# Cached keys turned by VectorE in 32x32 squares, with scores on 32x32 tiles

### What is the reference?

```python
def dilated_attention_sample(q, k_new, v_new, cache_k, cache_v, rel_bias):   # q: 8 x 8 x 12 x 64
    kc = jnp.concatenate([cache_k, k_new], axis=1)                           # cache: 8 x 2048 x 12 x 64, f32
    vc = jnp.concatenate([cache_v, v_new], axis=1)
    for w, d in ((128, 1), (512, 4), (2048, 16)):
        j = jnp.arange(w // d + 1)
        idx = n_past + jnp.arange(n_new)[:, None] - j[None, :] * d
        logits = jnp.einsum('bthe,btjhe->bhtj', q, kc[:, idx]) * scale + bias
        ...                                                                  # softmax, times vc[:, idx]
    return merge_branches(outs, lses)
```

### What was edited?

VectorE turns the keys in place, in squares of 32x32, and `kt_sb` and its copies go. There are two key buffers in turn, and the keys of batch b+2 are loaded when the scores of batch b are done. The scores run on 32x32 tiles: four groups of rows by three of columns, each group of rows with its own PSUM bank, 96 products of 320 columns for a batch. They need the queries of each 32 features repeated on all four groups of partitions (`q_rep`, made once by 16 products and four ScalarE copies, and `q_wide`, filled for each batch). Bias and maximum are taken bank by bank. The diff is cut to its core; the lines headed @@ name the place.

```diff
@@ buffers @@
-        k_sb = view(KX, KB, DA)
-        kt_sb = view(KTX, AC, NCACHE)
+        k_buf = [view(KX, KB, DA), view(KTX, KB, DA)]
+        FG = DA // 32
+        q_wide = view(MX, FG, 32)
+        q_rep = view(P, FG, NTOK - SEQ)
@@ sync @@
+            def load_keys(b):
+                par, which = b % 2, slice(b, b + 1)
+                load_low(ck, k_buf[par], which, 0, k_low_in[par][0])
+                load_low(ck, k_buf[par], which, 1, k_low_in[par][1])
+                load_high(ck, k_buf[par], which, k_high_in[par])
+            load_keys(0)
...
-            load_keys(ck, slice(1, 2), 0)
+            sp.wait_ge(proj_done, len(UNITS))
+            load_keys(1)
...
             sp.dma_start(wo_sb, wo_d).then_inc(wo_in, 16)
-            load_keys(ck, slice(2, 3), 1)
+            sp.wait_ge(s_done, 1)
+            load_keys(2)
             for b in range(1, NB - 1):
+                if b < NB - 2:
+                    sp.wait_ge(s_done, b + 1)
+                    load_keys(b + 2)
                 load_values(slice(b, b + 1), b)
-                if b < NB - 2:
-                    load_keys(ck, slice(b + 2, b + 3), b + 1)
@@ scalar @@
-                for n in first_keys(s):
-                    if n % 2 == 1:
-                        act_first_turned(n)
+            act.wait_ge(vec_out, 64)
+            act.wait_ge(qr_done, 1)
+            for g in range(4):
+                ins = nc.scalar.copy(q_rep.rearrange("p (c g) t -> p g c t", g=4)[:, g],
+                                     bank(3 + g, 0, AC * 64).rearrange("p (c t) -> p c t", c=AC))
+            ins.then_inc(qr_ready, 1)
...
-                if more:
-                    act_turned(0, b + 1)
-                    act_turned(1, b + 1)
-                    act_turned(2, b + 1)
@@ vector @@
+            def turn_keys(par, js):
+                part = k_buf[par][:, js, :].rearrange("p j d -> p (j d)")
+                return v_.transpose(part, part)
+            def turn_group(par, group, times):
+                dve.wait_ge(k_low_in[par][group] if group < 2 else k_high_in[par], times * (16 if group < 2 else 64))
+                turn_keys(par, slice(4 * group, min(4 * group + 4, KB))).then_inc(k_ready, 1)
@@ vector, the prompt's loop over s @@
-                for n in first_keys(s):
-                    if n % 2 == 0:
-                        dve_first_turned(n)
+                j = s - LAG
+                if 0 <= j < KB:
+                    if j % 4 == 0:
+                        dve.wait_ge(k_low_in[0][j // 4] if j < 8 else k_high_in[0], 16 if j < 8 else 64)
+                    ins = turn_keys(0, slice(j, j + 1))
+                    if j in (3, 7, KB - 1):
+                        ins.then_inc(k_ready, 1)
@@ queries(cols, own), behind the copies into qbd @@
+                wide = q_wide.rearrange("p (j m h) w -> p j m h w", j=3, m=4)
+                for m in range(4):
+                    ins = v_.tensor_copy(wide[:, :, m, :, 8 * m:8 * m + 8],
+                                         q_rep.rearrange("p (j m h) t -> p j m h t", j=3, m=4)[:, :, m, :, own])
@@ dve_batch(b, par, times, first, more) @@
-                V(v_.tensor_tensor_reduce(prob[0:96, 0:NCACHE], ps[0:96, 0:NCACHE], s_bias[0:96, 0:NCACHE], 1.0, -3e38,
-                                          ALU.add, ALU.max, st[0:96, 12:13]))
...
+                for a in range(4):
+                    ins = v_.tensor_tensor_reduce(blocks[0][:, :, a], bank(a, 0, 32 * KB)[0:96].rearrange("p (j k) -> p j k", k=32),
+                                            blocks[1][:, :, a], 1.0, -3e38, ALU.add, ALU.max, st[0:96, 18 + a:19 + a])
...
                 if not first:
                     mask_output(b - 1)
                 if more:
-                    dve_turned(0, b + 1)
+                    turn_group(1 - par, 0, times)
                 if not first:
                     keep_output(b - 1)
                 if more:
-                    dve_turned(1, b + 1)
-                    dve_turned(2, b + 1)
+                    turn_group(1 - par, 1, times)
...
                 v_.tensor_copy(pt_sb[0:64, KB, :], bank(7, 256, 352)[0:64]).then_inc(st_dve, 1)
+                if more:
+                    turn_group(1 - par, 2, times)
@@ tensor @@
-                for n in first_keys(s):
-                    first_turn(n)
...
+            for g in range(4):
+                for a in range(0, 128, 32):
+                    ins = mm(bank(3 + g, 0, AC * 64)[a:a + 32].rearrange("p (c t) -> p c t", c=AC),
+                             ident[:, 32 * g:32 * g + 32], q_t[:, :, SEQ:NTOK], start=True, stop=True, tile_position=(0, a))
+            ins.then_inc(qr_done, 1)
...
+            def cached_scores(keys):
+                for n in range(FG // 3):
+                    for a in range(4):
+                        for j in range(3):
+                            f, rows = FG // 3 * j + n, slice(32 * a, 32 * a + 32)
+                            ins = mm(bank(a, 0, 32 * KB)[32 * j:32 * j + 32].rearrange("p (j k) -> p j k", k=32),
+                               q_wide[rows, f, :], keys[rows, :, 32 * f:32 * f + 32], start=n == 0, stop=n == FG // 3 - 1,
+                               tile_position=(32 * a, 32 * j))
+                return ins
@@ pe_batch(b, par, first, more) @@
-                pe.wait_ge(kt_dve, b * 9 + 10)
-                pe.wait_ge(kt_act, b * 9 + 10)
-                scores(bank(0), lambda c: kt_sb[:, c, 0:512])
-                scores(bank(1), lambda c: kt_sb[:, c, 512:1024])
-                scores(bank(2, 0, 256), lambda c: kt_sb[:, c, 1024:NCACHE])
-                scores(bank(2, 256, 320), lambda c: k_t[:, c, SEQ:NTOK]).then_inc(s_done, 1)
+                pe.wait_ge(k_ready, b * 3 + 3)
+                scores(bank(4, 0, 64), lambda c: k_t[:, c, SEQ:NTOK])
+                cached_scores(k_buf[par]).then_inc(s_done, 1)
...
-                    keys(0, b + 1)
...
-                    keys(1, b + 1)
-                    keys(2, b + 1)
```

More of the change, by code:

```diff
@@ L122, in layer_kernel @@
         KTX = VX + KB * DA
-        kt_sb = view(KTX, AC, NCACHE)
-        MX = KTX + AC * NCACHE
-        assert MX <= 24576
+        k_buf = [view(KX, KB, DA), view(KTX, KB, DA)]
+        MX = KTX + KB * DA
+        FG = DA // 32
+        q_wide = view(MX, FG, 32)
+        assert MX + FG * 32 <= 24576
         P = 24576
@@ L261, in layer_kernel @@
         rw_in = sem("rw_in")
-        ada_used, ada_late, hot_in, k_high_in, v_in, wo_in = map(
-            sem, ("ada_used", "ada_late", "hot_in", "k_high_in", "v_in", "wo_in"))
-        k_low_in = [sem(f"k_low_in{half}") for half in range(2)]
+        ada_used, ada_late, hot_in, v_in, wo_in = map(sem, ("ada_used", "ada_late", "hot_in", "v_in", "wo_in"))
+        k_low_in = [[sem(f"k_low_in{par}_{half}") for half in range(2)] for par in range(2)]
+        k_high_in = [sem(f"k_high_in{par}") for par in range(2)]
         up_in = [sem(f"up_in{m}") for m in range(KC // 2)]
@@ L282, in layer_kernel @@
             sem, ("ps_done", "pmax_ready", "pexp_ready", "pnorm_ready", "pt_done", "pt_copied", "pv_done", "po_copied"))
-        qbd_ready, kt_done, kt_dve, kt_act, s_done, s_max, s_exp, st_done, st_act, st_dve = map(
-            sem, ("qbd_ready", "kt_done", "kt_dve", "kt_act", "s_done", "s_max", "s_exp", "st_done", "st_act", "st_dve"))
+        qbd_ready, k_ready, qr_done, qr_ready, s_done, s_max, s_exp, st_done, st_act, st_dve = map(
+            sem, ("qbd_ready", "k_ready", "qr_done", "qr_ready", "s_done", "s_max", "s_exp", "st_done", "st_act", "st_dve"))
         v_used, sv_done, om_ready, so_done, so_copied = map(
@@ L340, in layer_kernel @@
         KEYS_FROM = 12
[L342 to L353, removed]
         def used(n):
@@ L400, in _ @@
             sp.wait_ge(*used(len(RING) - SLOTS + 1))
-            load_low(ck, k_sb, slice(0, 1), 0, k_low_in[0])
-            load_low(ck, k_sb, slice(0, 1), 1, k_low_in[1])
-            load_high(ck, k_sb, slice(0, 1), k_high_in)
+            def load_keys(b):
[4 more added lines that the diff above has]
+            load_keys(0)
             sp.wait_ge(*used(len(RING) - SLOTS + 3))
@@ L412, in _ @@
             sp.dma_start(query_sum[0:96], t["query_sum"].rearrange("p (a b) -> p a b", a=3)).then_inc(hot_in, 16)
[L414 to L420, removed]
             def load_values(b, used):
@@ L517, in _ @@
             pool.dma_start(out[6][0].rearrange("b s h e -> (b s) (h e)"), v_nat[0:64, 2, :]).then_inc(out_kv, 16)
-            pool.wait_ge(zn_ready, 1)
-            pool.dma_start(out[4][0, 0], z_nat[0:2, :]).then_inc(out_kv, 16)
-            pool.dma_start(out[7][0].rearrange("b s c -> (b s) c"), z_nat[2:18, :]).then_inc(out_kv, 16)
             pool.wait_ge(ada_late, 1)
@@ L525, in _ @@
                                ada_sb[32 * j:32 * j + 1 + NB, 1:3, :]).then_inc(vec_out, 16)
+            pool.wait_ge(zn_ready, 1)
+            pool.dma_start(out[4][0, 0], z_nat[0:2, :]).then_inc(out_kv, 16)
```

(99 more changed lines are left out.)

### What did one profiled run look like?

One profiled execution on the slowest core, in us unless ns is written; L12 is line 12 of the kernel. 1 busy time (PEld: TensorE's weight loads), 2 busy tenths in 40 slices (PEclk: granted clock), 3 DMA queues, 4 the chain that ended last, 5 costly groups with the idle time before them and its releaser, 6 DMA issues.

```text
span 1425.7 us, 22384 instructions
## 1 busy us (share of the span) xinstructions
PE 1378.0 (97%) x7929; PEld 585.1 (41%) x7930; DVE 519.1 (36%) x1159; ACT 242.8 (17%) x432; POOL 24.3 (2%) x45
## 2 busy tenths in 40 slices
PE   5999999999989999999999999999999999999996
PEld 2655666665453333333333333333333333333332
DVE  2211356554674232333233332323332332323325
ACT  0001334443021111111111111111111111111111
POOL 0000000000030000000000000000000000000000
PEclk9999999999979999999999999999999999999998
DMA  9959457999948999999999988999999999998981
GB/s 361 372 204 350 174 182 304 417 419 379 349 142 319 399 422 418 427 426 424 427 427 426 426 364 371 414 425 427 425 425 425 428 426 425 424 425 322 419 346 37
DMA packets 62917, 524.78 MB, mean 368 GB/s; under 512 B 8732, under 2 KB 10325, under 8 KB 22762
## 3 DMA queue, kind: packets, MB, share of 16 engines
q1 hardware_dynamic: 58896, 517.61, 88.5%
q0 software_dynamic: 2160, 5.96, 1.2%
q10 hardware_dynamic: 1834, 0.84, 0.3%
HBM read 520.92 MB, written 3.46 MB: 368 GB/s over the span
## 4 chain that ended last, share of the span: by engine, by line
PE 81%; DMA 11%; issue 4%; DVE 2%; SPq 1%; ACT 0%; ACTq 0%; DVEq 0%; POOLq 0%
PE ps L1845 29%; PE ps L1925 14%; PE ps L1361 6%; DMA arena<-in_w_up 6%; PE ps L1783 5%; DMA arena<-in_cache_v 4%; PE ps L1737 3%; PE ps L1424 3%; PE ps L1652 3%; PE ps L1837 2%; PE ps L1594 2%; PE ps L1421 2%; PE ps L1741 2%; PE ps L1855 2%; DMA arena<-by_distance 1%
## 5 line engine op out<-in xcount | busy, mean ns | idle before, releaser
L1845 PE MATMUL ps<-arena 128*64 128x512 f32 x2048 | 451.3, 598 | 3.3 <-DMA arena<-in_w_up 3.3
L1845 PEld LDWEIGHTS ps<-arena 128*64 128x64 f32 x2048 | 144.3, 138 | 308.1 <-issue 300.2
L1925 PE MATMUL ps<-arena 128*64 128x512 f32 x1024 | 226.8, 595 | 0.1
L1361 PE MATMUL ps<-arena 128*128 128x128 f32 (+4 forms) x1071 | 151.8, 283 | 19.5 <-DVE arena L784 10.8
L1281 DVE TENSOR_SCALAR arena<-ps 128x512 f32<-128x512 f32 (+1 forms) x35 | 24.2, 691 | 367.6 <-PE ps L1845 306.1
L1361 PEld LDWEIGHTS ps<-arena 128*128 128x128 f32 (+4 forms) x1071 | 116.6, 144 | 82.4 <-issue 48.2
L1925 PEld LDWEIGHTS ps<-arena 128*64 128x64 f32 x1024 | 70.9, 137 | 150.2 <-issue 150.2
L727 ACT ACTIVATE arena<-arena 128x512 f32<-128x512 f32 (+1 forms) x35 | 22.1, 631 | 443.6 <-DVE arena L1281 443.6
L1216 DVE TENSOR_TENSOR arena<-arena,ps 128x512 f32<-128x512 f32 x32 | 22.1, 690 | 192.6 <-PE ps L1774 192.6
L1424 PE MATMUL ps<-arena 128*128 128x320 f32 x288 | 82.8, 439 | 1.9 <-DMA arena<-in_w_in 1.9
L1783 PE MATMUL ps<-arena 64*128 64x512 f32 x288 | 79.7, 637 | 0.0
(11 more groups left out here) (264 smaller groups left out, 979.8 us busy)
## 6 DMA issues: line engine op xcount, KB each, us to landing
arena<-in_w_up SPq DMA_DIRECT2D x128, 2048.0 KB, 15.7
arena<-in_w_down SPq DMA_DIRECT2D x128, 1024.0 KB, 13.5
arena<-in_w_ada SPq DMA_DIRECT2D x12, 2048.0 KB, 17.4
arena<-in_cache_k SPq DMA_DIRECT2D x16, 1536.0 KB, 14.4
arena<-in_cache_v SPq DMA_DIRECT2D x16, 1536.0 KB, 9.6
arena<-in_w_in SPq DMA_DIRECT2D x6, 2048.0 KB, 23.4
arena<-in_cache_k SPq DMA_DIRECT2D x32, 192.0 KB, 12.5
arena<-in_cache_v SPq DMA_DIRECT2D x32, 192.0 KB, 10.5
```

The lines of the kernel that those rows point to most:

```text
L1361: return nc.tensor.transpose(o, i, ident[0:n, 0:n])
L1845: ins = mm(bank(part)[64 * h:64 * h + 64], xe_t[:, 0, at:at + 64], up_w[:, k, FF * part + 512 * h:FF * part + 512 * h + 512], start=False, ...
L1925: ins = mm(bank(3)[64 * h:64 * h + 64], a_t[:, 0, at:at + 64], dn_w[:, kk, 512 * h:512 * h + 512], start=kk == 0, stop=kk == KC - 1)
```

### What were the times without the change?

| | |
|---|---|
| time, median of 3 runs (lowest to highest) | 1432.75 us (1425.68 to 1432.79) |
| the profiled execution: its own time, its span | 1427.61 us, 1425.7 us |
| TensorE busy (matmul) | 1378.0 us, 97% |
| VectorE busy, ScalarE busy | 519.1 us, 242.8 us |
| mean transfer rate over the span | 368 GB/s |
| scores of the cached batches (L1577), first to last start | 213.8 to 346.1 us |

### Faster or slower?

Slower: a run takes 2.1% more time than it did.

| | before | after |
|---|---|---|
| time, median | 1430.24 us (4 runs, 1425.68 to 1432.79) | 1458.16 us (4 runs, 1456.25 to 1460.98) |
| ratio, 95% interval | | 1.0206, 1.0183 to 1.0229 |
| profiled execution: own time, span | 1427.61 us, 1425.7 us | 1458.65 us, 1456.9 us |
| first scores end to last scores end | 218.5 to 346.4 us: 127.9 us | 223.0 to 377.2 us: 154.2 us |

The kernel became slower by 28 us. In the two profiled executions, whose spans are 31.2 us apart, the stretch between the first and the last batch's scores is 26.3 us longer, the first scores end 4.5 us later, and the rest agrees within 0.4 us.

What follows compares the result with a forecast made beforehand. Transfers bound a batch before at 18.4 us; VectorE plus scores would then take 21.5 us. Six periods cost 18 us, score block 1, clock 5 to 10, start returns about 5: 1452 us, range 1425 to 1485.

Steps and rivals of the forecast that it cites:

- the serial chain that was forecast: Between two batches' scores: VectorE turns all the next keys while PE waits; VectorE ends near 15.3 us, then the scores follow.
- the start: Before the first scores: turns leaving the start, and earlier key loads, return about 5 us.
- the score term: Each batch's scores: 96 products of 32x32 in 192 records, taken as 5.5 to 6 us against 4.72 us before.
- A batch was bound by transfers at 18.4 us: Batch loop before: 7.86 MB of keys and values at 427 GB/s set the period, with PE's turns and copies beneath.
- six such periods: Batch loop: periods of about 21.5 us against 18.4 us, costing 18 us over six.
- a longer score block: Scores: the slightly larger score block costs 1 us in the total.
- the clock: TensorE in the loop: idling some 8 us per batch may lower the granted clock and cost another 5 to 10 us.
- VectorE would be done 15.3 us after the scores: VectorE per batch: mask ends near 5.8 us, turning takes 8 to 9 us, probability copies add 0.9 us.
- The turning itself: VectorE's key turns per batch: 7,680 elements a partition at a plain operation's 1,536 in 1.76 us, 8 to 9 us.
- The way to the other side: Batch loop: faster turns or scores fit the chain under 18.4 us, leaving only the earlier start: 1423 us; faster 0.19.

### Why was the prediction right, and which of its terms were off?

The forecast was 1452 us, slower; 1458.16 us was measured. The main cause of the slowdown is the serial chain that was forecast: VectorE turns the next batch's keys after one batch's scores and before the next one's, where TensorE can only wait. Leaving those turns out brought the ratio to before from 1.0206 to 1.0088; doing two of the three groups during the scores, with the work unchanged, brought it to 1.0126. The rest, 0.9% without any turns, is not separated into causes. The forecast change was about 19 us and the measured one 28; the difference is about that of the start, which was to give back 5 us and cost 4.5. That the score term comes near its measured size is luck, as said below.

- *A batch was bound by transfers at 18.4 us and would become bound by VectorE plus scores at about 21.5 us.* Right: 22.3 us on average, with a DMA share of 0.90 and 0.86 in two of these batches, where it had been 1.02. The forecast had 18 us for six such periods, 1 us for a longer score block and 5 to 10 us for the clock; the stretch from first to last scores grew by 26.3 us, and the three terms add up to 24 to 29.
- *VectorE would be done 15.3 us after the scores.* 14.4 us. The turning itself, priced at 8 to 9 us from a plain VectorE operation, took 3.36 + 3.35 + 1.75 = 8.46 us. A plain operation's rate carried over to the in-place 32x32 turn.
- *The scores would take 5.5 to 6 us, because the shortest records had cost 33 ns each.* They took 6.4 to 7.6 us in most batches, so the size was not far off, but by luck: the reason was wrong. In a run that kept TensorE busy in its idle time, with products whose result nobody reads, the block takes 4.93 us, 25.7 ns a record, so 33 ns was no floor. Without that the block is long because its first microseconds run at a granted clock of 0.50, to which the clock had fallen while TensorE waited on VectorE's turns twice in a batch (2.75 and 3.64 us). The Trainium skill, in "TensorE: Matmul & The Clock Gate", Part 1, says that the array has two states, 1.2 GHz when idle or cold and 2.4 GHz when busy or warm; the two levels of 0.50 and 1.00 in the pieces of one batch agree. The Trainium skill, in "TensorEngine Tiling (Array Packing)", Key Properties, says that different tiles can execute matmuls in parallel; this case agrees, since at a clock of 1.00 the twelve tiles took 61,440 columns in 4.93 us, where the three tiles of 128x32 of the kernel before took 16,128 in 4.72 us.
- *The clock would cost 5 to 10 us on top.* The clock fell as expected, to 0.70 to 0.77 over a batch. But keeping TensorE busy left the kernel at 1454.54 us, 3.6 us less and within the intervals, although it shortened the scores by about 2 us a batch and, in the profiled execution, the stretch from first to last scores by 7.9 us: in four of seven batches the values then waited 0.3 to 2.3 us for a transfer queued behind the next keys. With the values' transfer put first as well, the time was 1449.72 us and a settled batch took 19.94 us. So part of what the clock costs hides behind that transfer, and the two cannot be added up as separate terms. The order of the transfers alone was not tried.
- *The start would give back 5 us.* This step failed. The first scores ended 4.5 us later, at 223.0 us instead of 218.5: they started 1.05 us later and took 3.4 us longer. The turns in the prompt's loop were free (its steps take 4.29 us in both traces), and the loop lost TensorE's 60 turns, but the 16 products that repeat the queries take 2.8 us of TensorE ahead of the first scores, and the first score block took 8 us instead of 4.7, with a gap of 2.3 us inside it. About 2 us of the delay stood there already at 100 us, ahead of all that was changed, so that part is taken for scatter between executions; without it the start gained about 0.9 us, not 5.
- *The way to the other side was a chain that fits under 18.4 us.* It does not fit even at full clock, by 19.94 to 18.4 us. And the 18.4 us themselves were not reached: with all turns left out a batch still took about 20 us, with waits of 2 to 5 us for values and a DMA share of 0.98 at 392 to 396 GB/s in two whole batches, where two of the kernel before had 1.01 at 412 to 424 GB/s. So with the loads asked for as they are now, a shorter chain meets transfers of about 20 us, not 18.4. Why they move less was not tested; that the keys are asked for only at the end of the scores, and ahead of the values, is one candidate.

What stays open: how the remaining 0.9% without turns divides between the transfers, the lowered clock, the products for the queries and the gaps in the scores. In one profiled execution each, 16.1 us apart, the kernel without turns ends its first scores 6.5 us later than the kernel before, its stretch from first to last scores is 5.3 us longer, and 4.3 us come behind it.

### What carries over to other kernels?

Taking work off a saturated-looking engine gains nothing where transfers set the period (with all turns gone from the loop a batch was still no shorter than before), and the engine that takes the work over may turn an overlap into a sum: add up what now lies between two dependent steps before counting what was removed. A second buffer overlaps nothing by itself; the order of the instructions on the consuming engine decides, as moving two turns ahead of one wait showed (from 1.0206 to 1.0126). When one link of such a loop is shortened, look at once for the next wait: a transfer queued early for the batch after next can delay the one that the current batch needs.

### What did the runs show of the hardware that was not expected?

- Twelve 32x32 tiles worked side by side: 96 f32 products of 320 columns (192 records, 61,440 columns) took 4.93 us at a granted clock of 1.00. That is 3.6 times the columns per microsecond of the kernel before, whose three tiles took 16,128 in 4.72 us.
- The granted clock changed level twice in a batch: to 0.50 within a wait of 2.75 us, ahead of the longer wait for the turns, and back to 1.00 some microseconds into the scores. Eleven products behind the shorter wait took 2.02 us in every batch of the loop, and 1.12 or 1.13 us where TensorE was kept busy.
- The same cache loads moved 412 and 424 GB/s at a DMA share of 1.01 in two whole batches of the kernel before, and 392 and 396 GB/s at 0.98 in two without turns, although TensorE waited for values there.
- The first score block has a gap in which TensorE waited for nothing that the profile shows, in all six executions with the unrolled 32x32 scores (2.3 to 2.8 us); the kernel before has none there. In after:

```profile
215.19 4.72 PE L1532 MATMUL ps<-arena 32*32 32x320 f32 x183
...
222.23 0.74 PE L1532 MATMUL ps<-arena 32*32 32x320 f32 x9 [2.32 <-issue]
```

Later batches show such gaps (0.8 to 2.7 us) in five of the six executions, but only where a copy of the score code runs for the first time: in the first pass of the rolled loop or in the last batch, never in a later pass. That would fit code that has to be loaded, and the profile counts 22 instruction packets where before had 18, but no run isolated it.
